# Two rings of weight slots resized, the order of a block changed, and casts placed by a model, in a retention and RG-LRU layer on 8 cores

### Which function is being tuned?

```python
# x (8, 8192, 1024) float32; one layer; CHUNK 64, 4 retention heads, q/k 128 wide a head, v 256
h = layer_norm(x, ln_in_g, ln_in_b)
proj = h @ w_in[0]      # (1024 x 7168): q 512, k 512, v, g_ret, x_lru, g_lru, m_ret, m_lru 1024 each
q, k, v, g_ret, x_lru, g_lru, m_ret, m_lru = split(proj)
ret = head_group_norm(chunk_retention(rotary(q), rotary(k), v), ret_gn_g, ret_gn_b)
ret_branch = (silu(g_ret) * ret) @ w_ret_proj[0]
xc = causal_depthwise_conv(x_lru, conv_w, conv_b)            # width 4
hl = rg_lru(xc, w_rg_a, b_rg_a, w_rg_x, b_rg_x, lru_lambda)  # 8 blocks of 128, a scan over the sequence
lru_branch = (silu(g_lru) * hl) @ w_lru_proj[0]
merged = sigmoid(m_ret + b0) * ret_branch + sigmoid(m_lru + b1) * lru_branch
out = layer_norm(2 ** 0.25 * h + merged @ w_out[0], ln_out_g, ln_out_b)
```

### What does the change do?

Ring t has 3 slots instead of 4 and ring s 10 instead of 6 (the same bytes of SBUF). In the first half, the output items of macro tile i-2 stand behind all eight V items instead of between those of V1. In a block, ML follows MR directly, and the scores and the earlier gates go ahead of MR; the transpose of a retention tile (macro tile 0) goes to the end of the block. Casts are placed by a small model of the cast queue. The mask and the two vectors of the group norm are read with the first input. The steps of the input norm stand further apart in the plan, the bank holding times have other numbers, and some semaphores are shared.

```diff
-N_T = 4
-N_S = 6
+N_T = 3
+N_S = 10
@@ first_norm
-                              ("x_ld", 0, 3), ("r_ld", 0), ("k_ld", 0, K_SMALL))):
+                              ("x_ld", 0, 3), ("r_ld", 0), ("k_ld", 0, K_SMALL), ("k_ld", 0, K_MASK), ("k_ld", 0, 4), ("k_ld", 0, 5))):
         p.put(-40.0 + 0.1 * n, *step)
-    for n, at in ((K_MASK, 14.0), (4, 22.0), (5, 24.0)):
-        p.put(at, "k_ld", 0, n)
@@ first_half
-    for n in range(12 if cur else 0):
+    for n in range(8 if cur else 0):
...
-        if n < 8:
-            project_qk(p, i, n // 4, n % 4)
-        else:
-            project_v(p, i, 0, n - 8)
+        project_qk(p, i, n // 4, n % 4)
...
         if i < PE_MACROS and n >= 4:
-            turn_qk(p, i, (n - 4) // 4, n % 4)
-    for s in range(NS):
-        if cur:
-            project_v(p, i, 1, s)
-        if out:
+            turn_qk(p, i, 0, n - 4)
+    for n in range(8 if cur else 0):
+        project_v(p, i, n // 4, n % 4)
+        if i < PE_MACROS and n < 4:
+            turn_qk(p, i, 1, n)
+    if out:
+        for s in range(NS):
             output(p, y, s)
@@ block
         if j:
             gates(p, i, j - 1)
+        if j < 7:
+            scores(p, i, j + 1)
     if old:
         te = p.pe(ITEM_US, "mr", e, j)
         p.put(te + 0.1, "t_mr", e, j)
+        te = p.pe(ITEM_US, "ml", e, j)
+        p.put(te + 0.1, "t_ml", e, j)
     if cur:
-        if j < 7:
-            scores(p, i, j + 1)
-        if i == 0 and j:
-            turn_ret(p, 0, j - 1)
         te = p.pe(ITEM_US, "g", i, j)
...
-    if old:
-        te = p.pe(ITEM_US, "ml", e, j)
-        p.put(te + 0.1, "t_ml", e, j)
-    if cur and j:
-        branch_gate(p, i, j - 1)
     if old:
         te = p.pe(ITEM_US, "pr", e, j)
...
+    if cur and j:
+        branch_gate(p, i, j - 1)
+        if i == 0:
+            turn_ret(p, 0, j - 1)
@@ placing of casts
-FIRST_CASTS = {"t": -26.0, "s": -7.0}
+FIRST_CAST_AT = -26.0
+CAST_LEAD_US = 8.0
+CAST_US = {"t": 10.0, "s": 2.7}
+def place_casts(p, due):
+    clock, kept = FIRST_CAST_AT, {}
+    while due:
+        def ready(c):
+            left, old, use = due[c]
+            if (c[0], old) in due:
+                return float("inf")
+            return min(max(left, kept.get((c[0], old), left)), use - 4.0) if old is not None else left
+        clock = max(clock, min(ready(c) for c in due))
+        c = min((c for c in due if ready(c) <= clock), key=lambda c: due[c][2])
+        at = max(ready(c), clock - CAST_LEAD_US)
+        use = due.pop(c)[2]
+        clock += CAST_US[c[0]]
+        p.put(at, "cast", *c)
+        p.put(max(at + 0.5, min(clock + 2.0, use + 0.5)), "keep", *c)
+        kept[c] = max(at + 0.5, min(clock + 2.0, use + 0.5)) + 5.0
@@ with_loads
-                if fresh:
-                    at = max(at, min(kept.get((r, old), at) + 6.0, first[u][0] - 6.0))
+            left = FIRST_CAST_AT if old is None else last[units[old]][0] + ITEM_US + 0.05
+            if fresh:
+                casts_due[r, j] = (left, old, first[u][0])
             else:
-                at = FIRST_CASTS[r] + 0.1 * j
...
+                p.put(max(left, first[u][0] - T_AHEAD_US) if r == "t" else left, "load", r, j)
+    place_casts(p, casts_due)
@@ bank_table
-HOLD_US = {"qk": 5.0, "v": 8.0, "y": 4.5, "xl": 7.6, "sc": 4.0, "kv": 3.5, "a": 2.6, "i": 2.6, "mr": 5.8, "g": 8.3, "o": 5.4,
-           "ml": 6.7, "gl": 5.4, "pr": 6.3, "pl": 5.9, "ht0": 2.2, "ht1": 2.2, "qt": 2.2, "rt": 2.2}
+HOLD_US = {"qk": 7.0, "v": 8.0, "y": 4.5, "xl": 8.6, "sc": 5.0, "kv": 4.4, "a": 3.2, "i": 3.2, "mr": 6.2, "g": 8.0, "o": 5.4,
+           "ml": 5.2, "gl": 5.1, "pr": 5.6, "pl": 4.6, "ht0": 2.2, "ht1": 2.2, "qt": 2.2, "rt": 2.2}
```

More of the change, by code:

```diff
@@ L65, in input_norm @@
     p.put(at + 6.0, "a_st", m, s)
[L66 to L70, removed]
+    p.put(at + 12.5, "a_n", m, s)
+    p.put(at + 14.2, "a_b", m, s)
+    p.put(at + 18.0, "a_c", m, s)
+    p.put(at + 20.5, "a_t", m, s)
+    p.put(at + 20.6, "a_sv", m, s)
 def first_norm(p):
     for n, step in enumerate((("x_ld", 0, 0), ("k_ld", 0, K_VEC), ("k_ld", 0, 0), ("x_ld", 0, 1), ("k_ld", 0, 1), ("x_ld", 0, 2),
-                              ("x_ld", 0, 3), ("r_ld", 0), ("k_ld", 0, K_SMALL))):
+                              ("x_ld", 0, 3), ("r_ld", 0), ("k_ld", 0, K_SMALL), ("k_ld", 0, K_MASK), ("k_ld", 0, 4), ("k_ld", 0, 5))):
         p.put(-40.0 + 0.1 * n, *step)
-    for n, at in ((K_MASK, 14.0), (4, 22.0), (5, 24.0)):
-        p.put(at, "k_ld", 0, n)
     for s in range(NS):
@@ L218, in block @@
         p.put(te + 6.6, "o_b", i, j)
-        p.put(te + 9.5, "r_sv", i, j)
-    if old:
-        te = p.pe(ITEM_US, "ml", e, j)
-        p.put(te + 0.1, "t_ml", e, j)
-    if cur and j:
-        branch_gate(p, i, j - 1)
+        p.put(te + 9.6, "r_sv", i, j)
     if old:
@@ L245, in make_plan @@
             if i + 1 < min(nm, PE_MACROS) and j in H_TURNS:
-                input_norm(p, i + 1, H_TURNS.index(j), p.now - 19.0)
+                input_norm(p, i + 1, H_TURNS.index(j), p.now - 20.0)
                 turn_h(p, i + 1, H_TURNS.index(j))
@@ L292, in with_loads @@
              for r in "ts"}
-    seen, kept = set(), {}
+    seen, casts_due = set(), {}
     for r, units in rings.items():
@@ L305, in with_loads @@
             slots[r].append(Slot(sl, old, casts[sl], loads[sl]))
[L306 to L309, removed]
-                if fresh:
-                    at = max(at, min(kept.get((r, old), at) + 6.0, first[u][0] - 6.0))
-            else:
-                at = FIRST_CASTS[r] + 0.1 * j
[L314 to L317, removed]
+            left = FIRST_CAST_AT if old is None else last[units[old]][0] + ITEM_US + 0.05
+            if fresh:
+                casts_due[r, j] = (left, old, first[u][0])
+            else:
+                p.put(max(left, first[u][0] - T_AHEAD_US) if r == "t" else left, "load", r, j)
+    place_casts(p, casts_due)
     return p.order(), rings, slots, {u: last[u][1] for u in last}, bank_table(p)
-HOLD_US = {"qk": 5.0, "v": 8.0, "y": 4.5, "xl": 7.6, "sc": 4.0, "kv": 3.5, "a": 2.6, "i": 2.6, "mr": 5.8, "g": 8.3, "o": 5.4,
-           "ml": 6.7, "gl": 5.4, "pr": 6.3, "pl": 5.9, "ht0": 2.2, "ht1": 2.2, "qt": 2.2, "rt": 2.2}
+HOLD_US = {"qk": 7.0, "v": 8.0, "y": 4.5, "xl": 8.6, "sc": 5.0, "kv": 4.4, "a": 3.2, "i": 3.2, "mr": 6.2, "g": 8.0, "o": 5.4,
+           "ml": 5.2, "gl": 5.1, "pr": 5.6, "pl": 4.6, "ht0": 2.2, "ht1": 2.2, "qt": 2.2, "rt": 2.2}
 def bank_table(p):
@@ L432, in Sem @@
             return st.enter_context(nc.semaphore(name))
-        k_ln = [Sem("k_ln%d" % i) for i in range(6)]
-        k_mask, k_small, k_vec, k_rgw, k_set, k_dq, k_t0 = [
-            Sem("k_" + n) for n in ("mask", "small", "vec", "rgw", "set", "dq", "t0")]
+        k_ln = [Sem("k_ln%d" % i) for i in range(3)]
+        k_tab, k_vec, k_rgw, k_set, k_dq, k_t0 = [
+            Sem("k_" + n) for n in ("tab", "vec", "rgw", "set", "dq", "t0")]
         w_in = {"t": [Sem("t_in%d" % i) for i in range(N_T)], "s": [Sem("s_in%d" % i) for i in range(N_S)]}
@@ L440, in build_program @@
         x_in = [Sem("x_in%d" % i) for i in range(2)]
-        x0_in = [Sem("x0_in%d" % i) for i in range(NS)]
         a_hT = [Sem("a_hT%d" % i) for i in range(NS)]
         a_sv = [Sem("a_sv%d" % i) for i in range(2)]
-        a0_sv = [Sem("a0_sv%d" % i) for i in range(NS)]
         k_id, h_mm, h_c, b_qt, b_qc, r_mm, r_c = [Sem(n) for n in ("k_id", "h_mm", "h_c", "b_qt", "b_qc", "r_mm", "r_c")]
@@ L497, in slot_of @@
         def slot_of(r, j):
-            return (ring_t if r == "t" else ring_s)[slots[r][j].slot]
+            sl = slots[r][j].slot
+            if r == "t":
+                return ring_t[sl][:]
+            return ring_s[sl][:]
         def load(q, e, r, j):
@@ L504, in load @@
             kept(q, r, first_of[r, u])
-            e.dma_start(out=slot_of(r, j)[:], in_=(wts_d if r == "t" else wss_d)[u]).then_inc(w_in[r][slots[r][j].slot], 16)
+            e.dma_start(out=slot_of(r, j), in_=(wts_d if r == "t" else wss_d)[u]).then_inc(w_in[r][slots[r][j].slot], 16)
         def x_tile(a):
@@ L515, in x_landed @@
         def x_landed(a):
-            return (x0_in[a], 16) if a < NS else (x_in[a % 2], 16 * ((a - NS) // 2 + 1))
+            return (h_in[a], 16) if a < NS else (x_in[a % 2], 16 * ((a - NS) // 2 + 1))
         def h_saved(a):
-            return (a0_sv[a], 16) if a < NS else (a_sv[a % 2], 16 * ((a - NS) // 2 + 1))
+            return (f_sv[a], 16) if a < NS else (a_sv[a % 2], 16 * ((a - NS) // 2 + 1))
         def hT_tile(q, m, s):
@@ L785, in act_program @@
                     q.wait_ge(c_rg, c - 1)
[L786 to L789, removed]
+                    q.wait_ge(f_sv[1], 16 * max(m, 1))
                     e.activation(sg[c % 2], src("g", m, t[2]), AF.Silu).then_inc(g_s, 1)
@@ L834, in act_program @@
                     q.wait_ge(e_m, n)
[L835 to L838, removed]
+                    q.wait_ge(f_sv[0], 16 * (m + 1))
```

(36 more changed lines are left out.)

### What does the profiler show before the change?

How to read it: one execution, slowest core, us unless ns; L and a number is a source line. 1 busy time by engine, 2 the same in 40 slices (tenths; PEclk the granted TensorE clock), 3 DMA queues, 4 the chain that set the end, 5 groups by cost and what they waited for, 6 DMA issues and landing times.

```text
span 2641.0 us, 47262 instructions; the slowest of 8 cores (2618.4 to 2641.0 us)
## 1 busy us (share of the span) xinstructions
PE 2426.0 (92%) x11680; PEld 1130.2 (43%) x11680; DVE 2091.9 (79%) x3350; ACT 1727.6 (65%) x2360; POOL 1862.7 (71%) x1939
## 2 busy tenths in 40 slices
PE   5468887999999999999999999999999999999987
PEld 2123333444444444444444444444444444444433
DVE  5374665979889797888979797998979798897763
ACT  3386662857768486776858586785858577684841
POOL 6265556777777777777777777777777777777653
PEclk9689898999999999999999999999999999999999
DMA  9865987686877769687676867777686868776564
GB/s 210 199 162 115 231 212 204 208 242 203 264 208 209 242 192 258 189 266 213 224 214 200 260 209 245 212 253 214 204 241 202 246 204 270 208 232 189 176 175 151
DMA packets 377368, 564.98 MB, mean 214 GB/s; under 512 B 204048, under 2 KB 219408, under 8 KB 359696
## 3 DMA queue, kind: packets, MB, share of 16 engines
q1 hardware_dynamic: 368752, 540.43, 68.0%
q0 software_dynamic: 8352, 21.53, 5.4%
HBM read 434.48 MB, written 103.81 MB: 204 GB/s over the span
## 4 chain that ended last, share of the span: by engine, by line
PE 48%; DVE 11%; DMA 11%; POOL 10%; issue 10%; ACT 7%; SPq 2%; DVEq 0%; POOLq 0%; ACTq 0%
PE pb L610 8%; PE pb L719 8%; PE pb L602 7%; PE pb L710 4%; PE pb L703 4%; PE pb L672 4%; PE pb L693 4%; PE pb L666 3%; DMA rs<-wss 3%; POOL xb L1081 3%; DMA rs<-ws 3%; PE pb L687 3%; DVE xc L999 3%; PE pb L618 2%; POOL ta L1143 2%
## 5 line engine op out<-in xcount | busy, mean ns | idle before, releaser
L999 DVE SCALAR_TENSOR_TENSOR xc<-pb,dq,xc 128x511 f32<-128x511 f32 (+2 forms) x384 | 285.9, 745 | 36.5 <-ACT xc L801 6.7
L1158 POOL TENSOR_TENSOR mrg<-ob 128x512 bf16<-128x512 f32 x128 | 252.6, 1974 | 41.5 <-DVE ob L1029 41.3
L693 PE MATMUL pb<-hT,rs 128*128 128x512 bf16 x1024 | 243.4, 381 | 32.9 <-ACT ti L817 22.5
L988 DVE SCALAR_TENSOR_TENSOR rA<-rA,grs,gB 128x256 f32<-128x256 f32 x256 | 270.2, 1095 | 2.9 <-POOL grs L1106 2.7
L618 PE MATMUL pb<-rt,hT 128*128 128x512 bf16 x1024 | 254.1, 393 | 10.9 <-DMA rt<-wt 10.9
L687 PE MATMUL pb<-hT,rs 128*128 128x512 bf16 x1024 | 245.1, 383 | 17.2 <-DMA rs<-ws 13.9
L703 PE MATMUL pb<-retT,rs 128*128 128x512 bf16 x1024 | 245.3, 383 | 11.3 <-DMA rs<-ws 11.3
L710 PE MATMUL pb<-lruT,rs 128*128 128x512 bf16 x1024 | 246.0, 384 | 8.8 <-POOL lruT L1152 7.7
L610 PE MATMUL pb<-rt,hT 128*128 128x512 bf16 x1024 | 235.1, 383 | 16.8 <-DMA rt<-wts 16.0
L1115 POOL TENSOR_TENSOR rB<-rA,ob 128x512 bf16<-128x512 f32 x128 | 165.2, 1291 | 119.9 <-DVE rA L988 118.7
L672 PE MATMUL pb<-hT,rs 128*128 128x512 bf16 x1024 | 243.2, 380 | 4.7 <-DMA rs<-wss 4.7
(11 more groups left out here) (118 smaller groups left out, 5362.4 us busy)
## 6 DMA issues: line engine op xcount, KB each, us to landing
rs<-wss SPq DMA_DIRECT2D x720, 256.0 KB, 4.0
rt<-wts SPq DMA_DIRECT2D x120, 1024.0 KB, 7.0
ob<-hscr SPq DMA_DIRECT2D x64, 512.0 KB, 7.0
out<-ob SPq DMA_DIRECT2D x64, 512.0 KB, 3.1
xb<-x SPq DMA_DIRECT2D x60, 512.0 KB, 4.8
hscr<-xb SPq DMA_DIRECT2D x60, 512.0 KB, 3.3
rscr<-rB SPq DMA_DIRECT2D x120, 128.0 KB, 3.3
rs<-ws POOLq DMA_DIRECT2D x48, 256.0 KB, 6.7
```

What stands on the lines that cost most here:

```text
L693: i = e.matmul(to, w[:, kc * 128:(kc + 1) * 128], hT[m % 3][:, kc, :], start=(kc == 0), stop=(kc == 7))
L988: i = e.scalar_tensor_tensor(part, part, grs[p][:, hl:hl + 1], gB[:, hp * 512 + hl * 256:hp * 512 + (hl + 1) * 256], ALU.mult, ALU.add)
L999: e.scalar_tensor_tensor(xc[p][:, n:512], x[:, 0:512 - n], Q(w, c), xc[p][:, n:512], ALU.mult, ALU.add).then_inc(d_cv, 1)
```

### How long did it take before?

| | |
|---|---|
| measured, median of 3 runs | 2651.48 us (2643.81 to 2652.79) |
| profiled execution | 2642.55 us, span of the slowest core 2641.0 us |
| spans of the 8 cores | 2618.4 to 2641.0 us |
| TensorE busy (PE) | 2426.0 us, 92% |
| VectorE busy (DVE) | 2091.9 us, 79% |
| ScalarE busy (ACT) | 1727.6 us, 65% |
| GpSimd busy (POOL) | 1862.7 us, 71% |
| DMA | 564.98 MB, mean 214 GB/s |
| mean granted TensorE clock | 0.971 to 0.976 |

### What happened to the run time?

Run time went up by 3.9%.

The changed kernel is slower: 2788.86 us median of 4 runs (2748.77 to 2847.26) against 2648.34 us median of 4 runs before; the ratio is 1.0386, 95% interval 1.0354 to 1.0418. The ratio leaves out executions in which one die had a lower clock; the median holds two of them, so the ratio is the better number: 1.0386 x 2648.3 = 2750 us. The profiled execution of the changed kernel took 2748.77 us, its slowest core 2747.2 us (before: 2642.55 and 2641.0 us). So 106.2 us have to be found.

What follows compares the result with a forecast made beforehand. The prediction took the kernel to be bound by TensorE once it runs. From 2651 us it took 45 us for the start-up and added 6 us (21 us of ring stall less 15 from the order): 2612 us, range 2570 to 2660.

Steps and rivals of the forecast that it cites:

- Step 1: Steady part: W1's load into the ring of three comes late, 1.5 us of stall on each of 14 macro tiles, 21 us.
- The slower ending: Each macro tile: W1 loads land 5 us or more late, 70 us against 45 us gained, 2676 us; chance of slower 0.13.
- Step 2: First 462 us: of 89 us of TensorE waits that the change addresses, half is kept as gain, about 45 us.
- Step 3: Steady part: the new order of a block gives back 15 us at most, of 28 us of named waits.

### Why was the prediction wrong?

The forecast was 2612 us, faster by 1.4%; measured was slower by 3.9%, about 2750 us.

**The main cause.** The ring of three 1 MB slots. With it, the output weight W1 can be loaded only when V0 (the weights of V's first half) is done, and in SyncE's in-order queue its load stood behind the four transposes of K. These held the queue for 12.4 us, 5.2 us of it by themselves and the rest in waits for the tiles of K that they read. The load was issued 9.1 us after its slot was free, and TensorE waited 5.3 us on average in each of 13 passes and then ran slower for a while. The twelve steady passes cost 89.4 of the 106.2 us by which the slowest core's span grew. With the load moved behind the first of the four transposes, and nothing else, the period of a pass went from 159.2 to 151.9 us (151.7 before) and the slowest core's span from 2747.2 to 2662.7 us. With four 1 MB and six 256 KB slots and all else as changed, the wait went too. With three 1 MB slots put into the kernel before, the wait came there, and the kernel took 1.0626 of its time.

**Step 1, the cost of the ring: right mechanism, wrong size.** The prediction named this wait, had W1 needed 8.7 us after V0's end, and put 1.5 us of stall on each macro tile, 21 us in all. It took the load to be issued when its slot came free. The first half of a pass grew by 49.3 - 41.6 = 7.7 us instead. The term left out was the place in an in-order queue. The slower ending that the prediction allowed for, W1 5 us late in each macro tile, had the wait about right (5.3 us), but left out the slower matmuls behind it and still held 45 us of gain from the start-up, so its 2676 us were too low.

The rest of the 7.7 us is the clock. Stretches of the changed kernel around one such wait (TensorE's busy us stand first behind the length, the granted clock is third from the end):

```profile
1225.00:1240.00 15.00, 14.89 (x69) 6.83 (x70) 7.92 (x12) 3.48 (x7) 13.31 (x14) 1.00 0.72 150
1240.00:1246.50 6.50, 0.47 (x3) 0.01 (x1) 0.69 (x1) 4.97 (x8) 3.85 (x10) 0.95 0.87 214
1246.50:1260.00 13.50, 13.43 (x56) 5.86 (x58) 9.12 (x14) 2.30 (x2) 4.53 (x5) 0.90 0.75 200
1260.00:1270.00 10.00, 9.90 (x52) 4.80 (x52) 9.10 (x17) 6.30 (x9) 8.76 (x7) 1.00 0.51 160
...
1404.50:1419.20 14.70, 14.51 (x55) 6.13 (x57) 9.97 (x15) 2.42 (x3) 5.27 (x5) 0.82 0.68 187
```

Behind the stall the granted clock is 0.90 on average, a mix of its levels of 1.2 and 2.4 GHz, before it is 1.00 again. The seven output items take 13.43 us; without the stall eight took 13.82 us, so seven 12.1 us. That is 1.3 us on top of 6.2 us, 7.5 us in this pass. It is one of the mildest: behind the thirteen waits the clock granted to these seven items is 0.80 to 0.90, and in the next pass (the last line, behind a wait of 5.0 us) they take 14.5 us, 2.4 more than without a stall. Over the twelve steady passes the waits are 5.5 us on average, and the slower items add some 2.3. The Trainium skill, "TensorE: Matmul & The Clock Gate", Part 1, says that the chip gates TensorE's clock by how busy it has been; the trace agrees, with 0.90 behind the stall.

**Step 2, 45 us from the start-up: wrong.** Nothing was gained: the fourth pass, where the start-up is over, began 13.5 us later than before (11.4 us as the mean of eight cores). The named waits did shrink: that behind the retention tile from 38.7 to 20.8 us, the 14.3 us of the retention matmul behind the mask are gone, and the 25.2 us for cast gate and projection weights too. But all of TensorE's waits together are 96.4 us in the first 208 us before and 103.2 after, and 33.9 and 37.0 us from 208 to 395 us. They came back under other names (changed kernel, 0 to 460 us):

```profile
PE pb L591 <- ACT hb L758: 27.7, 4, 7.7
PE pb L591 <- DVE mrg L911: 24.4, 3, 19.6
PE pb L606 <- POOL rB L1122: 20.8, 2, 18.0
PE pb L700 <- DVE ob L1031: 19.8, 2, 15.1
PE pb L623 <- DMA rt<-wts: 11.1, 2, 5.8
```

L591 makes the transposes of the input in the first two macro tiles, L606 those of the retention tile, L700 is the gate projection MR, L623 the V items.

The prediction reckoned only with the wait for W1 as the price of the third slot, and left out the third pass. W0 and W1 hold two of the three slots there, Q, K, V0 and V1 go one by one through the last, and TensorE waits 5.2 to 5.8 us for each, 21.8 us together. The first half of that pass took 67.3 us, against 59.2 before and 53.0 with four 1 MB and six 256 KB slots and all else as changed. With these rings the fourth pass began 16.5 us earlier than in the changed kernel (17.4 us as the mean of eight cores) and 3.0 us (6.0 us) earlier than in the kernel before. So the rings cost more than the start-up lost, and of the 45 us all the rest of the change gave back 3 to 6, hardly more than two executions of one program differ by.

SyncE's queue plays a part whose size isn't shown. SyncE has a copy to HBM for each cast, which waits until the cast has landed; in the changed kernel it waited 252.7 us for casts in the first 400 us, 124.5 before, and reads of x and weight loads stand behind these copies. One read of x issued at 306.59 us landed only 11.6 us later; VectorE waited 14.8 us for it with finished projections behind it in its own order, and MR 15.1 us for the bank that VectorE had to leave. With W1's load moved and the copies 10 us later, the waits for casts fell from 264.1 to 106.0 us, the fourth pass began 13.4 us earlier (5.8 us as the mean of eight cores) and the ratio fell from 1.0064 to 1.0017. But these waits alone don't tell when the start-up ends: with the casts placed by the old rule they were 107.6 us and the fourth pass began no earlier, and with the old rings they were 284.0 us and it began earliest of all. With only the first reads of x ahead, the first pass gained 8.5 us and the second lost 13.0 on the slowest cores.

**Step 3, up to 15 us from the new order of a block: nothing.** With W1's load moved behind the first K transpose, the waits for banks behind the gate activations are down (22.5 us from 1000 to 2400 us before, all at ML; now 3.4 us), but the scores wait 10.1 us for a bank that the G activation leaves and the gate matmuls 6.0 us for one that VectorE leaves, and the eight blocks of a pass take 110.4 us against 110.2. With six 256 KB slots the new order is a loss: 15.4 us of waits for PR's weights from 1000 to 2400 us, and a period of 154.4 us.

**What stays open.** By which path the later copies give back their 12 us, and what the two vectors read ahead of the weights cost; they weren't tried alone. The rings were changed together in the runs on the changed kernel, so that it is the third 1 MB slot and not the ten small ones that holds up the third pass is read from TensorE's waits for 1 MB units there, and from the kernel before with three 1 MB slots, whose third first half grew from 59.2 to 81.7 us.

### What carries over to other kernels?

Before a ring loses a slot, list for each load three times: slot free, place in its issuing queue, first use. The slack counts from the later of the first two, and a load whose slot is free can still stand behind transposes that wait for other data. Go through the first passes by themselves: a weight that is fetched early holds a slot, and with one slot left each load begins only when the unit before it is done. When a start-up is short of work on several engines, a removed wait is worth something only if the sum of all waits in that stretch falls; look for the in-order queue that they share.

### What did the runs show of the hardware?

Four transposes of 128 KB each held SyncE's queue for 12.4 us in a row in the changed kernel: 1.19 to 1.46 us each, and between them waits of up to 3.6 us for their sources. A plain 1 MB load takes 0.33 to 0.53 us of the queue in these rows. The Trainium skill, "Trainium Kernel Development and Optimization", Key Constraints, says that DMAs issued from several engines share the same 16 DMA engines and that more issuers save only the sequencer's issue time. Here the DMA engines were not the limit while the load stood in the queue: they moved 150 GB/s from 1225 to 1240 us, against 213 GB/s on the average of the steady part. That another issuer would help wasn't tried.

A load of 1 MB put between transposes did not suffer from them: the eight output items behind it ran without a gap in the pass shown.

Behind each of the thirteen waits for W1, 2.9 to 7.5 us long, TensorE's granted clock was 0.80 to 0.90 over the seven output items that followed (13 to 15 us). In the pass shown it was 1.00 again after them, and with W1's load moved it was 1.00 over the same items.
